# A hybrid encoder block on eight cores: order of the first loads, gate output written in token order, output product's weights loaded during attention

### What does this kernel compute?

```python
def swiglu(h, w_gate, w_up, w_down):
    return (jax.nn.silu(h @ w_gate) * (h @ w_up)) @ w_down

def s5_mixer(...):
    ...                                   # scan over time
    y = jax.nn.gelu(y.reshape(bsz, seq, SSM_WIDTH))
    y = y * jax.nn.sigmoid(y @ w_glu.astype(f32) + b_glu.astype(f32))
    return y.astype(u.dtype)

def reference(x, positions, ...):
    ...
        x = x + 0.5 * swiglu(rms_norm(x, ffn1_norm[l]), ffn1_w_gate[l], ffn1_w_up[l], ffn1_w_down[l])
        z = rms_norm(x, mix_norm[l]) @ w_in[l]
        y_ssm = s5_mixer(z[..., :o1], ...)
        y_att = mla_mixer(z[..., o1:o2], z[..., o2:o3], z[..., o3:], cos, sin, ...)
        y = jnp.concatenate([rms_norm(y_ssm, ssm_out_norm[l]), rms_norm(y_att, attn_out_norm[l])], axis=-1)
        x = x + y @ w_out[l]
        x = x + 0.5 * swiglu(rms_norm(x, ffn2_norm[l]), ffn2_w_gate[l], ffn2_w_up[l], ffn2_w_down[l])
        x = rms_norm(x, final_norm[l])
```

### Which lines change?

Four things change. At entry the four input pieces of the second half wait for the last piece of the first half, and everything but the first two weight slabs (skip table, next gate and up slabs, first down slab, the two table blocks) waits for the last piece. In `Glu` VectorE writes each gated block straight into `xn` in token order, unscaled, in place of ScalarE's copy to a second buffer; the reciprocal roots are written in token order too (`rt`), and the 16 scalings, in place in `xn`, are done by VectorE between the halves of the first four heads. GpSimd issues the first four `w_out` slabs ahead of the heads' memsets, two more after the fourth head, and the last two after the eighth. The roots of the first query group wait for `Glu`'s roots in place of its scalings.

```diff
--- before.py
+++ after.py
@@ -223,6 +223,9 @@
                 sp.dma_start(out=dst, in_=src).then_inc(self.s_ld, 16)
             for i in range(8):
                 hb, q = i // 4, i % 4
+                if i == 4:
+                    sp.wait_ge(s_piece[3], 16)
                 sp.dma_start(out=xT[:, 4 * q:4 * q + 4, half(hb)], in_=x_pre[:, 4 * q:4 * q + 4, half(hb)]).then_inc(s_piece[i], 16)
             for dst, src in ((self.identf[:], ident_d), (kidx[:], kidx_d)):
                 sp.dma_start(out=dst, in_=src).then_inc(self.s_id, 16)
@@ -514,6 +517,7 @@
             g.dma_start(out=self.Dl[:], in_=dl_d).then_inc(self.s_dl, 16)
 
         def sp(self, sp):
+            sp.wait_ge(s_piece[7], 16)
             sp.dma_start(out=self.Yf[:], in_=cblk_d).then_inc(self.s_c, 16)
             sp.dma_start(out=self.Xf[:], in_=bblk_d).then_inc(self.s_b, 16)
             for g in range(1, 10):
@@ -566,12 +570,13 @@
             self.d0 = ringD.take([(s_down, self.dt + 32 * (k // 2 + 1)) for k in range(NS)])
 
         def pool(self, g):
-            if self.side is not None:
-                self.side.pool_first(g)
             def gu(k):
                 ringR.load(g, self.r0 + 2 * k, self.wg[k])
                 ringR.load(g, self.r0 + 2 * k + 1, self.wu[k])
             gu(0)
+            if self.side is not None:
+                g.wait_ge(s_piece[7], 16)
+                self.side.pool_first(g)
             gu(1)
             if self.before is not None:
                 self.before.free_down_slots(g)
@@ -1182,7 +1187,8 @@
             self.s_ln = sem("glu_ln"); self.s_rs = sem("glu_rstd"); self.s_n = sem("glu_normed")
             self.r0 = ringR.take([(self.s_z, 4 * i + 4) for i in range(4)])
             self.gt = [at("glu_t%d" % i, 156 + 2 * i, [128, HB]) for i in range(2)]
-            self.y2 = at("glu_y2", 140, [128, 8, 8, 128], BF16)
+            self.rt = at("glu_rt", 92, [128, T])
 
         def pool(self, g):
             for i in range(4):
@@ -1217,9 +1223,10 @@
             for i in range(16):
                 oc, jh = i // 2, i % 2
                 a.wait_ge(self.s_z, i + 1)
+                if i >= 2:
+                    a.wait_ge(self.s_o, i - 1)
                 a.activation(out=self.gt[i % 2][:], in_=ps[:, i % 2, :], func=AF.Sigmoid, bias=col(C_BGLU + oc)).then_inc(self.s_sg, 1)
                 a.wait_ge(self.s_y, i + 1)
-                a.activation(out=self.yh(self.y2, oc, jh), in_=self.gt[i % 2][:], func=AF.Copy).then_inc(self.s_o, 1)
                 if i >= 2:
                     a.wait_ge(self.s_sum, i - 1)
                 a.activation(out=sqt[i % 2][:], in_=self.gt[i % 2][:], func=AF.Square).then_inc(self.s_sq, 1)
@@ -1227,21 +1234,26 @@
                 a.wait_ge(self.s_sum, 15 + jh)
                 a.activation(out=rstd[jh][:], in_=ps[:, 2 + jh, :], func=AF.Ln, scale=1.0 / 1024, bias=epsc[:, 0:1]).then_inc(self.s_ln, 1)
                 a.wait_ge(self.s_ln, jh + 1)
-                a.activation(out=rstd[jh][:], in_=rstd[jh][:], func=AF.Exp, scale=-0.5).then_inc(self.s_rs, 1)
+                a.activation(out=self.rt[:, :].rearrange("p (k j) -> p j k", j=8)[:, 4 * jh:4 * jh + 4, :],
+                             in_=rstd[jh][:].rearrange("p (j k) -> p j k", k=128), func=AF.Exp, scale=-0.5).then_inc(self.s_rs, 1)
 
         def dve(self, v):
             for i in range(16):
                 oc, jh = i // 2, i % 2
                 v.wait_ge(self.s_sg, i + 1)
                 v.tensor_tensor(out=self.gt[i % 2][:], in0=self.gt[i % 2][:], in1=self.yh(self.mix.y, oc, jh), op=ALU.mult).then_inc(self.s_y, 1)
-            v.wait_ge(self.s_o, 16)
-            for jh in range(2):
-                v.wait_ge(self.s_rs, jh + 1)
-                for c in range(8):
-                    v.scalar_tensor_tensor(out=xn[:, c, :].rearrange("p (k j) -> p j k", j=8)[:, 4 * jh:4 * jh + 4, :],
-                                           in0=self.y2[:, c, 4 * jh:4 * jh + 4, :], scalar=col(C_GSO + c),
-                                           in1=rstd[jh][:].rearrange("p (j k) -> p j k", k=128),
-                                           op0=ALU.mult, op1=ALU.mult).then_inc(self.s_n, 1)
+                v.wait_ge(self.s_y, i + 1)
+                v.tensor_copy(out=xn[:, oc, :].rearrange("p (k j) -> p j k", j=8)[:, 4 * jh:4 * jh + 4, :],
+                              in_=self.gt[i % 2][:].rearrange("p (j k) -> p j k", k=128)).then_inc(self.s_o, 1)
+        def scale(self, v, n):
+            if n == 0:
+                v.wait_ge(self.s_rs, 2)
+                v.wait_ge(self.s_o, 16)
+            c, hb = n // 2, n % 2
+            v.scalar_tensor_tensor(out=xn[:, c, half(hb)], in0=xn[:, c, half(hb)], scalar=col(C_GSO + c), in1=self.rt[:, half(hb)],
+                                   op0=ALU.mult, op1=ALU.mult).then_inc(self.s_n, 1)
 
 
 
@@ -1372,7 +1384,7 @@
         def query_root(self, a, g, s):
             a.wait_ge(self.s_qn, 2 * g + s + 1)
             if g == 0:
-                a.wait_ge(self.glu.s_n, 16)
+                a.wait_ge(self.glu.s_rs, 2)
             else:
                 a.wait_ge(self.s_q, 2 * g)
             a.activation(out=self.rq[s][:], in_=ps[:, 4, :], func=AF.Ln, scale=1.0 / 192, bias=epsc[:, 0:1]).then_inc(self.s_ql, 1)
@@ -1404,6 +1416,8 @@
         def dve(self, v):
             c = Count(self.s_dv)
             v.wait_ge(self.s_rp, 16)
+            v.wait_ge(self.glu.s_sum, 16)
+            v.wait_ge(self.glu.s_o, 16)
             for g in range(8):
                 pr, hb = g // 2, g % 2
                 ra, rb = self.ra
@@ -1436,8 +1450,8 @@
 
 
     class AttCore:
-        def __init__(self, prep):
-            self.prep = prep
+        def __init__(self, prep, glu):
+            self.prep, self.glu = prep, glu
             S = lambda n: sem("ac_" + n)
             self.s_s = S("scores"); self.s_e = S("exps"); self.s_m = S("masked"); self.s_pv = S("pv_done")
             self.s_oe = S("o_evicted"); self.s_sl = S("sum_ln"); self.s_si = S("sum_inverse"); self.s_o = S("o_scaled")
@@ -1460,7 +1474,10 @@
             return [(qb, max(c - HB * qb, 0)) for qb in range(2) if c < HB * (qb + 1)]
 
         def pool(self, g):
+            self.out.pool_early(g)
             for n in range(128):
+                if n == 72:
+                    self.out.pool_middle(g)
                 if n % 16 >= 8:
                     c = self.c0(n)
                     g.wait_ge(self.s_e, n + 1)
@@ -1554,6 +1571,8 @@
                 v.wait_ge(self.s_si, i + 1)
                 v.tensor_tensor(out=self.o[:, sl], in0=self.Or[:, sl], in1=self.rs[:, sl], op=ALU.mult).then_inc(self.s_o, 1)
                 v.wait_ge(self.s_o, i + 1)
+                if i == 12:
+                    v.wait_ge(self.glu.s_n, 16)
                 v.tensor_copy(out=xn[:, 8 + h, sl], in_=self.o[:, sl]).then_inc(self.s_w, 1)
                 if h == 0:
                     v.tensor_tensor(out=self.acc[:, sl], in0=self.o[:, sl], in1=self.o[:, sl], op=ALU.mult).then_inc(self.s_acc, 1)
@@ -1562,6 +1581,9 @@
                     c.wait(v)
                     v.tensor_tensor(out=self.acc[:, sl], in0=self.acc[:, sl], in1=self.osq[:, sl], op=ALU.add).then_inc(self.s_acc, 1)
                     v.wait_ge(self.s_acc, i + 1)
+                if i < 8:
+                    self.glu.scale(v, 2 * i)
+                    self.glu.scale(v, 2 * i + 1)
             v.wait_ge(self.s_w, 16)
             for hb in range(2):
                 v.wait_ge(self.s_fr, hb + 1)
@@ -1576,17 +1598,23 @@
             self.s_y = sem("wout_done"); self.s_x = sem("wout_added")
             self.s_we = [sem("wout_extra%d" % i) for i in range(2)]
             self.r0 = ringR.take([(self.s_y, 18 + 2 * i) for i in range(4)])
-            self.d0 = ringD.take([(self.s_y, 26 + 2 * i) for i in range(2)])
+            self.d0 = ringD.take([(self.s_y, 26 + 4 * i) for i in range(2)])
             self.extra = [at("wout_e%d" % i, 181.5 + 8 * i, [128, 4096], BF16) for i in range(2)]
 
-        def pool(self, g):
+        def pool_early(self, g):
             for i in range(4):
                 ringR.load(g, self.r0 + i, wout_d[i])
+        def pool_middle(self, g):
+            g.wait_ge(self.core.s_pv, 64)
+            ringD.load(g, self.d0, wout_d[4])
+            g.dma_start(out=self.extra[0][:], in_=wout_d[5]).then_inc(self.s_we[0], 16)
+        def pool(self, g):
             g.wait_ge(self.core.s_pv, 128)
-            for i in range(2):
-                ringD.load(g, self.d0 + i, wout_d[4 + i])
-            for i in range(2):
-                g.dma_start(out=self.extra[i][:], in_=wout_d[6 + i]).then_inc(self.s_we[i], 16)
+            ringD.load(g, self.d0 + 1, wout_d[6])
+            g.dma_start(out=self.extra[1][:], in_=wout_d[7]).then_inc(self.s_we[1], 16)
 
         def sp(self, sp):
 
@@ -1599,11 +1627,12 @@
             if i < 4:
                 ringR.wait(pe, self.r0 + i)
                 return ringR.view(self.r0 + i, 16)
-            if i < 6:
```

(13 more changed lines are left out.)

### Where does the old version spend its time?

One profiled execution on the slowest core, in us unless ns is written; L12 is line 12 of the kernel. 1 busy time (PEld: TensorE's weight loads), 2 busy tenths in 40 slices (PEclk: granted clock), 3 DMA queues, 4 the chain that ended last, 5 costly groups with the idle time before them and its releaser, 6 DMA issues.

```text
span 3747.1 us, 47414 instructions; the slowest of 8 cores (3721.5 to 3747.1 us)
## 1 busy us (share of the span) xinstructions
PE 3501.7 (93%) x18068; PEld 1584.6 (42%) x18068; DVE 1535.8 (41%) x2267; ACT 684.7 (18%) x1045; POOL 137.6 (4%) x304
## 2 busy tenths in 40 slices
PE   4999999999998999999999996589799999999997
PEld 1444444444443444444444442234344444444443
DVE  2445555543357333333333575632333333333334
ACT  3111111111132000000000424477310000000002
POOL 0000000000000000000000001000000000000000
PEclk9999999999998999999999998799899999999998
DMA  7455555545454544433444562001533443433342
GB/s 172 74 91 96 96 100 103 104 93 99 82 153 106 90 79 81 77 68 68 79 77 92 163 166 66 1 23 46 113 57 64 81 92 68 90 68 68 68 87 94
DMA packets 97065, 327.38 MB, mean 87 GB/s; under 512 B 31152, under 2 KB 39728, under 8 KB 67664
## 3 DMA queue, kind: packets, MB, share of 16 engines
q0 software_dynamic: 32736, 236.01, 35.1%
q1 hardware_dynamic: 64112, 88.34, 7.3%
HBM read 526.76 MB, written 33.55 MB: 150 GB/s over the span
## 4 chain that ended last, share of the span: by engine, by line
PE 85%; DVE 6%; DMA 3%; ACT 2%; issue 2%; SPq 2%; DVEq 0%; ACTq 0%; POOL 0%; POOLq 0%
PE ps L603 24%; PE ps L641 22%; PE ps L645 22%; PE ps L814 3%; PE ps L1613 3%; DMA ssm_cs<-sb_tabt 1%; SPq L226 1%; PE ps L626 1%; PE ps L629 1%; PE ps L1496 1%; PE ps L1497 1%; PE ps L1481 1%; PE ps L175 1%; PE ps L1482 1%; DVE sb_xn L1241 1%
## 5 line engine op out<-in xcount | busy, mean ns | idle before, releaser
L641 PE MATMUL ps<-sb_xn,sb_wR 128*128 128x512 bf16 x4032 | 913.1, 380 | 0.0
L645 PE MATMUL ps<-sb_xn,sb_wR 128*128 128x512 bf16 x4032 | 911.3, 379 | 0.0
L673 DVE SCALAR_TENSOR_TENSOR sb_xT<-ps,sb_xT 128x512 f32<-128x512 f32 x1056 | 728.1, 691 | 216.2 <-PE ps L603 212.6
L645 PEld LDWEIGHTS ps<-sb_xn,sb_wR 128*128 128x128 bf16 x4032 | 394.6, 98 | 475.6
L641 PEld LDWEIGHTS ps<-sb_xn,sb_wR 128*128 128x128 bf16 x4032 | 392.9, 98 | 467.9 <-issue 2.2
L603 PE MATMUL ps<-sb_f1p_H,sb_wD 128*128 128x512 bf16 x1408 | 323.9, 390 | 23.1 <-DVE sb_xT L673 21.9
L603 PE MATMUL ps<-sb_f_H,sb_wD 128*128 128x512 bf16 x1408 | 310.1, 379 | 1.1 <-DVE sb_f_H L686 1.1
L603 PE MATMUL ps<-sb_f1o_H,sb_wD 128*128 128x512 bf16 x1408 | 310.1, 379 | 1.1 <-DVE sb_f1o_H L686 1.1
L686 DVE TENSOR_TENSOR sb_f1o_H<-sb_f1o_sg,ps 128x512 bf16<-128x512 f32 x88 | 60.4, 688 | 531.4 <-PE ps L645 522.2
L686 DVE TENSOR_TENSOR sb_f_H<-sb_f_sg,ps 128x512 bf16<-128x512 f32 x88 | 60.4, 688 | 530.2 <-PE ps L645 522.2
L603 PEld LDWEIGHTS ps<-sb_f1p_H,sb_wD 128*128 128x128 bf16 x1408 | 140.4, 100 | 200.3 <-issue 43.3
(11 more groups left out here) (254 smaller groups left out, 2290.5 us busy)
## 6 DMA issues: line engine op xcount, KB each, us to landing
sb_wR<-w1g POOLq DMA_DIRECT2D x44, 1024.0 KB, 9.9
sb_wR<-w1u POOLq DMA_DIRECT2D x44, 1024.0 KB, 12.7
sb_wD<-w1d POOLq DMA_DIRECT2D x44, 1024.0 KB, 14.7
sb_wR<-w2g POOLq DMA_DIRECT2D x22, 1024.0 KB, 8.5
sb_wR<-w2u POOLq DMA_DIRECT2D x22, 1024.0 KB, 9.9
sb_wD<-w2d POOLq DMA_DIRECT2D x22, 1024.0 KB, 11.6
sb_wR<-win POOLq DMA_DIRECT2D x14, 1024.0 KB, 11.2
sb_xT<-x_pre SPq DMA_DIRECT2D x8, 1024.0 KB, 32.4
```

Of the source, the lines that this page charges most:

```text
L641: ins = pe.matmul(ps[:, bg, :], lhsT=gsl[:, dc, fs], rhs=xn[:, dc, half(hb)], start=dc == 0, stop=dc == 15)
L645: ins = pe.matmul(ps[:, bu, :], lhsT=usl[:, dc, fs], rhs=xn[:, dc, half(hb)], start=dc == 0, stop=dc == 15)
L673: v.scalar_tensor_tensor(out=xT[:, dc, half(hb)], in0=ps[:, 4 + j % 3, :], scalar=0.5, in1=xT[:, dc, half(hb)], op0=ALU.mult, op1=ALU.add) ...
```

### What were the times without the change?

| | |
|---|---|
| time, 3 runs | 4007.64, 4015.61 and 3747.57 us |
| the profiled execution's own time | 3748.69 us |
| its span (slowest core) | 3747.1 us; cores 3721.5 to 3747.1 us |
| mean granted TensorE clock of the cores | 0.973 to 0.980 |
| busy PE / DVE / ACT / POOL | 93% / 41% / 18% / 4% of the span |
| chain that ended last | PE 85%, DVE 6%, DMA 3%, ACT 2%, issue 2% |

### What happened to the run time?

New time over old: 0.9839, so faster.

The changed kernel took 3687.74 us; the ratio to the kernel before is 0.9839, with a 95% interval of 0.9811 to 0.9867. Executions in which the cores of one die ran at a lower clock (4007.64 and 4015.61 us before, 4235.22, 4323.97 and 4332.82 us after) are left out of it, so that 3743.35, 3745.61 and 3747.57 us stand against 3687.74 and 3689.69 us. The profiled execution after has a span of 3686.2 us on its slowest core, 3665.9 us on its fastest, at granted clocks of 0.980 to 0.984.

What follows compares the result with a forecast made beforehand. TensorE, busy for 93% of the span, keeps nearly all its work, so only its idle time can be won: 3748 - 23 - 32 + 4 - 13 + 6 = 3690 us. Predicted 3688 us, range 3667 to 3708.

Steps and rivals of the forecast that it cites:

- The scalings leave their place behind the gate, 32 us: Behind the gate: TensorE's 30.7 us wait for the first value eviction goes; 32 us less with the short waits around.
- I took 6 us for that: Heads: two contiguous scalings of some 0.75 us between a head's halves; 4 x 1.5 = 6 us more over four heads.
- The copy in the gate's loop, 4 us more: Gate's loop: the strided writing stays as a VectorE copy; 4 us more taken, between 9 us more and some 6 shorter.
- the case that the strided copy costs the 2.3 us of the strided scaling: Gate's loop: at 2.3 us a copy VectorE sets a turn of 3.2 us, 9 us more over 16 turns.
- the other case that the prediction had named with some 6 us: Gate's loop: if the copy takes 1.3 us, the loop is some 6 us shorter.
- The first loads, 23 us less: Entry: with two slabs in the way, pieces follow at once; first feed-forward product at about 47 us, not 70.53: 23 less.
- the 24 us gap behind the first input piece: Entry: ScalarE got its second piece 23.97 us after finishing the first, while unneeded weight slabs moved; expected to close.
- The output product's slabs, 13 us less: Output product: TensorE's 13.5 us wait for the first slab goes; 13 us less.

### Why was the prediction right in its sum and not in each of its terms?

The main cause first: TensorE stood idle for 30.7 us behind the gate because VectorE did 16 strided scalings there, 36.6 us in one piece, ahead of the first value eviction. The change writes the gated blocks into token order while the gate's loop still runs, in which VectorE had idled for 37.9 us in all, and scales them in contiguous order later. That is worth 25 to 32 us, about half of the 60 us by which the kernel became faster (3747.57 to 3687.74 us; ratio 0.9839, 0.9811 to 0.9867). The gate's loop gives 4 us, the entry 16.5 and the output product's slabs 15, and the heads take 8 back. These are medians of the cores or differences between kernels. On the slowest core of each kernel the parts are 24.7 us in the attention preparation, 4.6 in the gate, 15.4 at the entry and 8.4 in heads and output product together, and 7.9 us more lie in the long stretch from the first feed-forward product to the gate, in which no work was changed; what made them was not traced.

- **The scalings leave their place behind the gate, 32 us: the size was nearly right, the reason only in part.** The stretch from the first product of the attention preparation to the first score fell by 25 to 32 us among cores at a like granted clock (132 to 101 us, 135 to 140 down to 111 us). I had put all of it down to the place. With the 16 contiguous scalings put back into the old place the stretch took 108 to 110 us on cores at a granted clock of 1.00, so some 22 us of the 30 come from the form, contiguous and in place (10.7 us for all 16 in place of 36.6), and 8 from the place. With the first query roots waiting for them again it took 108.8 to 113.0 us, so that wait is worth 2 to 3 us at most.
- **The place won nothing in the end.** The two scalings between a head's halves stand ahead of an eviction that TensorE waits for. I took 6 us for that; the heads grew by 8, from 191.0 to 191.7 us on the eight cores (each core's wait for the first slab taken off) to 199.1. With the scalings behind the head's second half they took 191.4 us, with none in them 191.3 us, so these scalings are all of it. The 8 us won in front of the values were paid back here, and the kernel with all scalings at once behind the gate took 3683 to 3692 us, the same as the changed one.
- **The copy in the gate's loop, 4 us more: wrong in sign.** The step that failed leaned to the case that the strided copy costs the 2.3 us of the strided scaling. The copy takes 1.3 us, VectorE's share of a turn is 0.7 + 1.3 us, and the chain now passes through the gate's products, ScalarE and VectorE in turn: 2.34 us a turn in place of 2.61. The stage took 46.2 us in place of 50.4, 4.2 us less, near the other case that the prediction had named with some 6 us.
- **The first loads, 23 us less: mis-sized, 16.5 measured** (first product at 53.5 us in place of 70.0, medians of the cores; back at 70.5 us with the old order). The failed step took the 24 us gap behind the first input piece as the gain. That gap did close, to 1.7 us, but ScalarE's program puts the first half's root behind the 17th and 18th square, whose blocks lie in the fifth piece, and from the squaring of that piece to the first product pass 12.3 us after and 13.0 before. So the gain is the one of the fifth piece, 57.54 to 42.77 us, 14.8 on these cores. Two things ate the rest: ScalarE waited 6.1 us for that piece, and the first piece was squared at 22.2 to 23.7 us on the eight cores in place of 15.6 to 20.5; why it comes later stays open. Holding the second half back is not to blame: without that wait the fifth piece was squared 1.1 us earlier, the fourth 4.7 us later, and the first product came at 53.0 us.
- **The output product's slabs, 13 us less: right, and 2 us short.** With the slabs issued behind the heads again, the wait of 13.0 us for the first was back, the heads and the output product together took 15 us longer, and the kernel took 3706 us. The heads' own waits were the same 12.7 us with and without loads during them, so the loads disturb nothing.

The terms as forecast make 58 us (3690 us; the 3688 us named at the end are 2 us below that sum), and the time fell by 60. On the slowest cores the entry fell short by 7.6 us and the scalings' place by 7.3; the gate's loop made up 8.6, heads and slabs 1.4, and the stretch without changed work 7.9. So the closeness of the sum is in good part luck.

The idle time before had a second price. The busy time by stretch of the kernel before, core 6 (PEclk is the third figure from the end):

```profile
2325.00:2365.00 40.00, 8.36 (x35) 3.08 (x35) 37.35 (x18) 7.97 (x13) 0.00 (x0) 0.59 0.00 0
2365.00:2385.00 20.00, 15.16 (x64) 5.14 (x64) 11.21 (x18) 11.68 (x22) 0.00 (x0) 0.72 0.00 1
2385.00:2405.00 20.00, 16.59 (x75) 6.51 (x76) 9.61 (x15) 11.26 (x21) 0.00 (x0) 0.83 0.00 1
2405.00:2425.00 20.00, 14.35 (x84) 5.64 (x83) 13.23 (x20) 14.09 (x26) 0.00 (x0) 1.00 0.00 0
```

While TensorE was busy for 8 of 40 us its granted clock fell to 0.59, so most of the stretch was at the lower of its two levels, and in the 40 us behind the wait it had 0.72 and 0.83. It did 64 and 75 products per 20 us there, against 84 at 1.00. A shorter wait can buy back some of this too; no run measures that share by itself. The Trainium skill describes the two levels as a gate that idleness closes and activity opens ("TensorE: Matmul & The Clock Gate", "What's actually happening"); the rows agree, with the fall standing in the idle stretch and the recovery behind it, which on this core took the next 40 us.

### What carries over to other kernels?

Before moving work off the place where another engine waits for it, look at its form: here an in-place contiguous pass at 0.7 us each left so little that its place no longer mattered for the kernel's time, and the reordering write cost nothing in a loop in which its engine idled. A chain of small operations between two evictions can be without slack even on an engine that is busy for 42% of the span: two scalings ahead of the second eviction cost 2 us a head here, and none behind it. For input in pieces, find the piece that the first product really hangs on, with the fixed work behind it, and size the gain by that piece's landing.

### What did the runs show of the hardware?

- Writing bf16 at a distance of 16 bytes went with a VectorE two-source scaling of 128x512 that took 3.4 times as long: 36.55 us for 16 (2.65 us each by their own durations) against 10.69 us for 16 (0.75 us each) in contiguous order and in place. A one-source copy from f32 with the same strided output took 1.32 us in the median (1.31 to 2.05), half of it. Both write the same pattern, so the pattern of the output alone does not set the price; what share the operands have was not measured. The Trainium skill says that each access to a new 16-byte line of the memory pays a penalty ("SBUF — State Buffer", "Door 1: The DMA port swizzle", the note on cachelines). Every element written here falls into a new line, and the direction agrees; the difference between scaling and copy needs more than that rule.
- With no scalings in it, the attention preparation ran at one of two levels on each of 40 cores in five kernels, 100.3 to 103.5 us on 14 and 110.4 to 111.1 us on 26. In the changed kernel the granted clock was mostly 1.00 in it on the fast cores and 0.83 to 0.91 on the slow ones, and which cores took which changed from kernel to kernel. A stage's gain under 10 us can't be read from one core there.
- The loads of six 1 MB slabs at the start and in the middle of the heads left the heads' waits at 12.7 us in total, the same as without them.
